# The 64-slot expert units of a hybrid decoder: two terms into gate and up with the parts side by side, three terms into down

**Profile.** The page is one execution under the profiler, slowest core; times in us unless marked ns, Lnnn a source line. Parts: engine busy times, 40 slices in busy tenths (PEclk is TensorE's granted clock), DMA queues, the critical chain, the costliest instruction groups (busy, mean ns, idle before and its releaser), DMA issues.

```text
span 1415.3 us, 18879 instructions
## 1 busy us (share of the span) xinstructions
PE 1394.1 (99%) x6747; PEld 1162.7 (82%) x6747; DVE 1185.8 (84%) x1545; ACT 1037.8 (73%) x1367; POOL 80.2 (6%) x108
## 2 busy tenths in 40 slices
PE   8999999999999999999999999999999999999997
PEld 8998888888897878888878888878888887888885
DVE  6968655545589699999999989999998999998997
ACT  6666544444479587888887788888788888878885
POOL 1000000000010100000040000012001002000000
PEclk9999999999999999999999999999999999999999
DMA  8554465555262599999999999999999999999995
GB/s 289 181 194 149 175 212 178 183 193 188 60 229 77 194 349 398 377 365 393 402 403 404 402 356 407 391 407 399 407 397 367 390 402 399 408 399 341 410 404 231
DMA packets 143064, 442.61 MB, mean 313 GB/s; under 512 B 8862, under 2 KB 20476, under 8 KB 142972
## 3 DMA queue, kind: packets, MB, share of 16 engines
q1 hardware_dynamic: 139772, 429.89, 80.4%
q0 software_dynamic: 3168, 11.54, 2.8%
q10 hardware_dynamic: 32, 0.01, 0.0%
HBM read 433.54 MB, written 7.86 MB: 312 GB/s over the span
## 4 chain that ended last, share of the span: by engine, by line
PE 85%; DVE 11%; ACT 2%; DMA 1%; issue 1%; SPq 0%; DVEq 0%; ACTq 0%
PE bank L591 81%; DVE w_lo L1961 8%; PE bank L1235 1%; DMA raw<-in_w_mem_kv_dram 1%; DVE qkT L2084 1%; DVE xT_lo L2644 1%; ACT w_hi L1404 0%; DVE act_f L2685 0%; PE bank L936 0%; PE bank L603 0%; DVE aT_hi L2695 0%; ACT xr L1539 0%; PE bank L1199 0%; PE bank L1038 0%; DVE xT_lo L2005 0%
## 5 line engine op out<-in xcount | busy, mean ns | idle before, releaser
L1961 DVE TENSOR_TENSOR w_lo<-raw,w_hi 128x1024 fp32r<-128x1024 f32 (+2 forms) x832 | 951.4, 1195 | 130.5 <-ACT w_hi L1404 125.7
L1404 ACT ACTIVATE w_hi<-raw 128x1024 fp32r<-128x1024 f32 (+2 forms) x832 | 835.0, 1043 | 223.4 <-PE bank L591 185.1
L591 PE MATMUL bank<-w_hi,xT_hi 128*128 128x512 f32 (+3 forms) x1358 | 527.2, 388 | 3.6 <-DVE w_lo L1961 1.6
L591 PE MATMUL bank<-w_hi,xT_lo 128*128 128x512 f32 (+3 forms) x1358 | 520.6, 383 | 0.0
L591 PE MATMUL bank<-w_lo,xT_hi 128*128 128x512 f32 (+3 forms) x1358 | 519.9, 383 | 0.0
L591 PEld LDWEIGHTS bank<-w_hi,xT_hi 128*128 128x128 f32 x1358 | 255.2, 188 | 53.7 <-issue 4.7
L591 PEld LDWEIGHTS bank<-w_hi,xT_lo 128*128 128x128 f32 x1358 | 254.9, 188 | 49.1
L591 PEld LDWEIGHTS bank<-w_lo,xT_hi 128*128 128x128 f32 x1358 | 255.3, 188 | 46.2
L591 PE MATMUL bank<-w_hi,aT_hi 128*128 128x512 f32 x544 | 218.8, 402 | 6.3 <-DVE w_lo L1961 6.2
L591 PE MATMUL bank<-w_lo,aT_hi 128*128 128x512 f32 x544 | 215.6, 396 | 0.0
L591 PEld LDWEIGHTS bank<-w_hi,aT_hi 128*128 128x128 f32 x544 | 102.8, 189 | 34.4 <-issue 6.9
(11 more groups left out here) (391 smaller groups left out, 766.0 us busy)
## 6 DMA issues: line engine op xcount, KB each, us to landing
raw<-in_we_gate_dram SPq DMA_DIRECT2D x112, 1024.0 KB, 8.8
raw<-in_we_up_dram SPq DMA_DIRECT2D x112, 1024.0 KB, 9.6
raw<-in_we_down_dram SPq DMA_DIRECT2D x112, 1024.0 KB, 9.8
raw<-in_w_gate_dram SPq DMA_DIRECT2D x14, 1024.0 KB, 5.0
raw<-in_w_up_dram SPq DMA_DIRECT2D x14, 1024.0 KB, 5.0
raw<-in_w_down_dram SPq DMA_DIRECT2D x14, 1024.0 KB, 4.8
raw<-in_w_in_dram SPq DMA_DIRECT2D x16, 768.0 KB, 5.9
raw<-in_w_out_dram SPq DMA_DIRECT2D x8, 1024.0 KB, 5.9
```

The costliest lines, as they stand in the source:

```text
L591: return pe.matmul(o, a, b, start=start, stop=stop, skip_group_check=True, **kw)
L1404: act.activation(split_piece(w_hi, c, shape, half), raw_piece(c, shape, half), ACT.Copy).then_inc(hi_ready, 1)
L1961: dve.tensor_tensor(split_piece(w_lo, c, shape, half), raw_piece(c, shape, half), F(split_piece(w_hi, c, shape, half)), ALU.subtract).then ...
```

**Old kernel.**

| | us |
|---|---|
| median of 3 runs | 1414.99 |
| their range | 1413.67 to 1415.04 |
| the profiled execution | 1416.98 |
| its span | 1415.3 |
| PE busy | 1394.1 (99%) |
| DVE busy | 1185.8 (84%) |
| ACT busy | 1037.8 (73%) |
| DMA queue of the weights, share of 16 engines | 80.4% |

**Computes.**

```python
def moe_swiglu(xn, w_router, we_gate, we_up, we_down):
    logits = (xn @ w_router).astype(jnp.float32)
    top_v, top_i = lax.top_k(logits, TOP_K)
    top_w = jax.nn.softmax(top_v, axis=-1)
    gates = jnp.sum(jax.nn.one_hot(top_i, N_EXPERTS, dtype=jnp.float32) * top_w[..., None], axis=-2)
    y = jnp.zeros_like(xn)
    for e in range(N_EXPERTS):
        y = y + gates[..., e:e + 1].astype(xn.dtype) * swiglu(xn, we_gate[e], we_up[e], we_down[e])
    return y
```

**Patch.** Only the narrow units change, besides the rows gathered for them and scattered from them.

- `gathered` writes the low part of x beside the high part: `xT_hi` holds the high part in columns 0-63 and the low part in columns 64-127. The gather fetches 64 rows, and PE turns 64.
- Gate and up take two terms (`FOLDED`): the products of that tile with w_hi and with w_lo. Rows 0-63 and 64-127 of a bank must then be summed. ACT copies each bank to SBUF (`kept`), and PE multiplies each 128x128 block with `stacked`, two unit matrices above each other, in fp32: this sums the two halves and turns them in one step (`gate_folded`, `up_folded`, 128x64 a block).
- The result is slots by columns already turned: ACT takes silu of 128x512 (`strip_silu`), DVE multiplies with the up bank (`strip_product`), ACT and DVE write high and low part (`strip_high`, `strip_low`). A strip is 1024 columns of the intermediate, the fourth one 512.
- Down takes three terms for 64 rows, and one scatter of 64 rows follows.

The core of the diff (`...` where lines are left out):

```diff
+        FOLDED = ((0, 0), (0, 1))
+        in_terms = lambda u: FOLDED if u in NARROW_UNITS else TERMS
...
-                parts = (slice(0, HALF_SLOTS), slice(HALF_SLOTS, P)) if u in NARROW_UNITS else (slice(0, P),)
-                for r in parts:
-                    pool.indirect_dma_start(h_rows, ..., y_out[r, :],
...
+                ns = slots_of(u)
+                pool.indirect_dma_start(h_rows, ..., y_out[0:ns, :],
+                                        None, compute_op=ALU.add).then_inc(sem("scattered"), 16)
...
+            def gate_folded(s, nb):
+
+                pe.wait_ge(sem("gate_kept"), s + 1)
...
+                for q in range(nb):
+                    last = mm(B[2][:, q * HALF_SLOTS:(q + 1) * HALF_SLOTS], silu_g[:, q * P:(q + 1) * P], stacked[:, :],
+                              True, True)
+                last.then_inc(sem("gate_folded"), 1)
+
+            def up_folded(s, nb):
+
+                pe.wait_ge(sem("up_kept"), s + 1)
...
+            def down_product(c, j, half, rows, cols, start, stop):
+
+                w = [split_piece(x, c + j // 2, DOWN, j % 2) for x in wS]
+                for a, b in TERMS:
+                    last = mm(B[4 + half][rows, :], eT[a][:, j, cols], w[b][:, 0, half * 512:(half + 1) * 512],
...
+            def narrow_unit(u, last=False):
...
+                e_in_wide(C_MOE + 4, UP_BANKS, more, FOLDED, inside=lambda: gate_folded(s, nb))
+                e_in_wide(C_MOE + 8, GATE_BANKS, more, FOLDED, inside=lambda: up_folded(s, nb))
+                e_in_wide(C_MOE + 12, UP_BANKS, more, FOLDED, inside=lambda: gate_folded(s + 1, nb))
+                e_down(C_MOE + 16, more, True, rows, strip_cols(0), ready(0), inside={FB: lambda: up_folded(s + 1, nb)})
...
+                e_in(c, 0, more, FOLDED)
+                e_in(c + 2, 1, more, FOLDED, inside=lambda: gate_folded(s + 3, FB))
+                inside = {2: lambda: up_folded(s + 3, FB)}
+                if not last:
+                    inside[5] = lambda: gathered_turned(u + 1)
+                e_down(c + 4, more, False, rows, strip_cols(2), ready(2), inside=inside)
+                e_down_end(c + 8, more, last, rows, strip_cols(3), ready(3))
+                finish_unit(u, last)
...
+            def kept(dst, banks, used, halves, name):
+
+                act.wait_ge(piece_used, used)
+                for half in range(halves):
+                    ins = act.activation(dst[:, half * FC:(half + 1) * FC], B[banks[half]][:, :], ACT.Copy,
+                                         scale=gslot[:, 1:2])
+                ins.then_inc(sem(name), 1)
...
+            def narrow_unit(u, last=False):
...
+                pieces(68, 73)
+                kept(silu_g, GATE_BANKS, used + 68, 1, "gate_kept")
+                pieces(73, 77)
+                strip_silu(s + 3, FB)
+                kept(act_f, UP_BANKS, used + 72, 1, "up_kept")
+                pieces(77, 82)
+                strip_high(s + 3, 3, FB)
+                pieces(82, 84)
+                if not last:
+                    gathered(u + 1)
...
+            def narrow_unit(u, last=False):
...
+                pieces(48, 67)
+                strip_product(s + 2, nb)
+                pieces(67, 70)
+                strip_low(s + 2, 2, nb)
+                pieces(70, 81)
+                strip_product(s + 3, FB)
+                pieces(81, 83)
+                strip_low(s + 3, 3, FB)
+                pieces(83, 84)
+                if not last:
+                    gathered(u + 1)
```

More of the change, by code:

```diff
@@ L1268, in e_down_end @@
                             if half == 0:
-                                ready(j)
-                            last = product(j, half)
+                                arrived(j)
+                            last = down_product(c, j, half, rows, cols, False, j == 3)
                             if half == 1:
@@ L1344, in next_turned @@
                         gathered_turned(u + 1)
-                e_down(c + 4, more, t, False, narrow, inside=next_turned)
-                e_down_end(c + 8, more, u, last, narrow)
-                if last:
-                    back(u - (NE - 1))
-                    return
-                e_in_wide(C_MOE + FFN_CHUNKS, GATE_BANKS, more, gathered=2 * u + 2)
-                pe.wait_ge(sem("y_scaled"), 2 * u + 2)
+                e_down(c + 4, more, False, every, every, turned(t), inside={FB: next_turned})
@@ L1354, in _ @@
             keep_busy(6, 6)
             start_unit(0, first=True)
-            for u in range(NE - 1):
-                unit(u, narrow=u in NARROW_UNITS)
-            unit(NE - 1, narrow=NE - 1 in NARROW_UNITS, last=True)
+            for u in range(NE):
+                (narrow_unit if u in NARROW_UNITS else unit)(u, last=u == NE - 1)
             pe.wait_ge(sem("units_known"), 1)
@@ L1895, in unit @@
                 if last:
[L1896 to L1907 removed]
+                    keep_rows(u, B[3])
@@ new lines, in unit, with pieces @@
+                finish_unit(u, last)
+            def narrow_unit(u, last=False):
+                more, lap, s, nb = FFN_CHUNKS * u, NF * u, 4 * narrow_before(u), 2 * FB
+                p0 = 2 * C_MOE
+                used = p0 + 2 * more
+                def pieces(a, b):
+                    for j in range(a, b):
+                        split_high(p0 + j, WROW, more, lap)
+                pieces(4, 13)
+                keep_gate(u)
+                act.wait_ge(sem("turned"), u + 1)
+                for i, g in enumerate((0, 16, 40)):
+                    up = g + 8
+                    if i:
+                        pieces(done, up + 5)
+                    kept(silu_g, GATE_BANKS, used + up, 2, "gate_kept")
+                    pieces(up + 5, up + 11)
+                    strip_silu(s + i, nb)
+                    pieces(up + 11, up + 13)
+                    kept(act_f, UP_BANKS, used + up + 8, 2, "up_kept")
+                    pieces(up + 13, up + 20)
+                    strip_high(s + i, i, nb)
+                    done = up + 20
+                    if i == 1 and last:
+                        keep_rows(u, B[2])
+                pieces(68, 73)
[6 more added lines that the diff above has]
+                pieces(82, 84)
@@ L1908, in unit @@
                 if not last:
-                    act.wait_ge(sem("y_scaled"), 2 * u + 2)
+                    gathered(u + 1)
+                    for j in range(4):
+                        split_high(p0 + 2 * FFN_CHUNKS + j, UP, more, lap)
+                finish_unit(u, last)
             gathered(0)
```

305 lines of the change are left out of this document (200 added, 105 removed).

**Predicted.** It took PE to bound wide units and DMA arrivals the end of narrow ones. Terms 2.1 + 2.1 + 1.0 + 2.3 - 1.2 - 1.0 = +5.3 us gave 1420.3 us, range 1403 to 1427.

**After the run.** Change in run time: +0.44%.

The changed kernel takes **1421.25 us** (median, 1419.50 to 1422.12), the kernel before on the same chip 1414.29 (1413.67 to 1415.04): ratio **1.0044**, 95% interval 1.0033 to 1.0056, so slower by 0.3 to 0.6%. The forecast was 1420.3. The profiled execution took 1420.34 with a span of 1418.6. Unit 5's lower clock in the profile before (2.4 us) may be most of them; that isn't shown.

What follows compares the result with a forecast made beforehand.

Steps and rivals of the forecast that it cites:

- The sum for units 1 and 3: Length added to each of these narrow units, stepped through their end from the chunks' arrival: +2.1 us each.
- A narrow unit goes at the pace of the DMA: In its last 25 us a narrow unit follows chunk arrivals, 2.56 us per chunk, with DVE busy beside it.
- The fold at 0.12: Price on PE of each of 56 added fp32 128x64 products, taken from the router's row: 6.9 us a narrow unit.
- In gate and up, where PE only waits more: PE's work in narrow units gets shorter in gate and up, where this only adds waits, and longer in down.
- The path behind chunk 38: Narrow unit's end: chunk at 702.91, split, silu, up copy, fold till 705.5, ten down pieces and a turn, to 720.5.
- what the DMA gets back: Stretches at reduced DMA rate in units 1, 3 and 5 recover 0.3 us a unit, -1.0 in the sum.
- Unit 5 at +1.0: Narrow unit with PE at the lower clock near its end: stepped between -0.3 and +2.1, taken as +1.0 us.
- The wides at -0.3: Wide units, bound by PE, turn smaller gathered rows for the next narrow unit: -0.3 us, four times, -1.2.
- Unit 7 at +2.3: Last narrow unit: chunk 38 at 1392.69, down ends at 1409.2, second `ys_hi` starts at 1409.3 instead of 1407.03: +2.3 us.
- Rival 1: DVE's pace, not the DMA's, sets narrow units: 3 us less, four times, so 1403 us; chance 20%.
- Rival 3: PE's clock falls after waits near each narrow unit's end, about 2.4 us each: +7 over the forecast, 1427; chance 15%.
- Rival 4: The terms cancel, with the copy 1 to 2 us sooner than stepped: within 1 us of 1415; chance 18%.

Runs made afterwards that it cites:

- e10: The kernel before with only half the bytes fetched for each expert chunk: 1413.23 us, ratio 0.9997.
- e1: The kernel before with gate and up of narrow units in two terms, 112 matmuls fewer in each, nothing added: 1410.88 us, ratio 0.9978.
- e9: The changed kernel measured once more, unaltered, in one job with the kernels it is compared with: 1420.24 us, ratio 1.0047.
- e3: The changed kernel with single turns of rows 0 to 63 in place of the fp32 folds: 1417.97 us, ratio 1.0019.
- e5: The changed kernel with only half the bytes fetched for each expert chunk: 1417.33 us, ratio 1.0018.
- e6: The changed kernel with ACT's two copies of the last strip moved ahead of the splits that wait for late chunks: 1417.44 us, ratio 1.0017.
- e12: As e6, with ACT's high part of strips 0 to 2 also moved one split later: 1414.78 us, ratio 1.0001.
- e2: The kernel before with gate and up of narrow units in two terms and half the bytes for each expert chunk: 1400.35 us, ratio 0.9897.
- e8: The kernel before with the next unit's low rows on DVE put behind the last split in narrow units: 1419.77 us, ratio 1.0035.

**Why the prediction came out right, and where it was not.**

The time, its sign and the range held. The sum for units 1 and 3 was +2.1 each; measured +0.8 and +1.1 in one profile, +1.7 and +1.8 in the other. Unit 7's share came out for another reason than mine, which is luck. Step by step:

- **"A narrow unit goes at the pace of the DMA": wrong** for the kernel before. Its unit is PE's row, 448 matmuls x 0.229 to 0.233, 28 turns and the gathered rows (about 107.7), with the one wait for DVE (1.35), and doesn't move when half of the bytes go (e10). The DMA's row, 42 x 2.56 = 107.5, is only 1.1 us shorter. (e1, with PE relieved, takes 106.8 to 108.0.) The same figure made the right forecast that nothing could be gained, for a bound that lies just under the real one.
- **The fold at 0.12: mis-sized**, 0.22 measured. PE's sum was to be -12.8 + 6.9 - 3.6 = -9.5; it is -12.8 + 12.2 - 3.6 = -4.2 us a unit.
- **"In gate and up, where PE only waits more": right**, but put at nothing, and it should have been priced. With half the bytes PE waits 5.9 us for `w_lo` and 0.9 for the gate copy in a unit, where it was 0.3 and the gap of 1.35: -4.2 + 6.8 - 1.65 = about +0.9, against +0.5 measured (109.1 to 108.6). No arrival is needed for this part of the loss.
- **The path behind chunk 38**: durations right, both ends off. The chunk came 1.8 us earlier in the unit than stepped; I had allowed 0.3 for what the DMA gets back. It moved 398 GB/s over the unit in place of the 393 of the earlier trace rows, which is an estimated 1.2 us in 91. This is the changed kernel in the stretch of the earlier trace rows with 370:
```profile
650.00:655.00 5.00, 5.00 (x24) 3.01 (x23) 5.00 (x6) 5.00 (x7) 0.00 (x0) 1.00 1.03 410
```
  PE, with dearer folds and waits for DVE, came 0.3 late instead of 1.5 early. From the last fold's end at 704.56 to `y_out` at 719.61 it is 15.0 us, as stepped; the fold's end came 1.3 us sooner in the unit than stepped, and that is the whole difference between +2.1 and +0.8. The path itself is real: e9 has it at chunk 36, e3 at both copies.
- **Unit 5 at +1.0**: it got 1.2 shorter, as the lower clock at its end went, and the gap of 2.10 ahead of it. **The wides at -0.3**: -0.32, -0.29 and -0.06.
- **Unit 7 at +2.3**: +2.76, but not through the late chunk 38: half the bytes leave its length at 111.29. The last unit's extra tables on DVE, 3.2 us without a split, hold PE up early in it; before, where PE took 1.37 us a piece, it had no gap there.
```profile
1328.54 0.50 PE L598 MATMUL bank<-w_hi,xT_hi 128*128 128x512 f32 x1 [2.21 <-DVE w_lo L2109]
...
1330.27 0.63 PE L598 MATMUL bank<-w_lo,xT_hi 128*128 128x512 f32 x1
...
1334.17 2.00 PE L598 MATMUL bank<-stacked,silu_g 128*128 128x64 f32 x16
...
1395.37 1.00 PE L598 MATMUL bank<-stacked,act_f 128*128 128x64 f32 x8
```
  From 1329.7 to 1332.8 us the granted clock is 0.50 and matmuls are 0.43 apart. The second gate fold starts 35.2 us into this unit and 32.7 into units 1, 3 and 5, that is 2.5 later; the last up fold 96.4 and 93.6 to 93.9, still 2.5 to 2.9 later. Without that gap the unit would be an estimated 108.4 to 108.8 long, against 108.58 before, so the gap is nearly all of the +2.76. The same gap is in e5, e6, e9 and e12. It wasn't tried to move the tables.
- **Rival 1** (DVE's pace, 1403): the stretches of 5 us in unit 1 after hold 407 to 411 GB/s for the most part and 415 once, as against the 435 of the Trainium skill's page "DMA: Bandwidth & Descriptors" (section "Where 436 GB/s comes from"), and with the bytes halved no unit got shorter than 109.1. (The forecast's own limit was no test: "holds more than 410" is true of the kernel before, which has 420 from 620 to 625 us.) DVE's pace does hold the gate and up stretches, but 3 us can't be gained by it, since PE's down pieces follow. **Rival 3** (lower clock) happened once, in unit 7, and not near its end. **Rival 4** came true in part (the up copy ended 2.0 us sooner in the unit than stepped, and PE was late for it), but the median is 5.2 us above its 1416.

So the forecast of the time was right with a cause that was half wrong: before, two walls stand one us apart and I named the one behind; after, DVE's splits in gate and up and PE in down share the unit, the arrivals cost 0.2 to 1.3 us of it, and the largest single loss, in unit 7, has a cause that I hadn't seen.

**What to carry to other kernels.**

An engine's waits for the DMA don't make the DMA the bound: halve the bytes of the kernel in question itself, not of a variant in which another engine was relieved. Where three engines are within a few per cent (here PE 108.6, DMA 107.5, DVE 104.9, the length of e2's units 3 and 5), price a trade by stretch: work taken off where another engine sets the pace of each piece (0.92 against 1.14) turns into waits, work added elsewhere is paid in full. Put no small copy that the bound engine needs behind a step that waits for a transfer.

**What the runs showed of the hardware.**

- An fp32 product stands in the trace as two records; one of 128x64 behind others of its kind takes 0.22 us (16 in 3.49), nearly a 128x512 fp32r product's 0.229. A turn of 64x64 takes 0.09 (8 in 0.71).
- After 2.1 to 2.2 us without work PE's granted clock fell to half, the 1.2 GHz level, in some places (unit 5 before, matmuls 0.43 apart; 1329.7 to 1332.8 after, 0.50) and not in another. e8 has both: PE stands still for 2.10 us at 718.79, and unit 2 has 1.00; it stands still for 2.10 us at 1178.21, and matmuls are 0.43 apart from 1179.6 to 1182.2.
